# Two heads' value products, written to opposite halves of the partitions and issued in turn

**Trace summary.** How to read it: one execution, slowest core, us unless ns; L and a number is a source line. 1 busy time by engine, 2 the same in 40 slices (tenths; PEclk the granted TensorE clock), 3 DMA queues, 4 the chain that set the end, 5 groups by cost and what they waited for, 6 DMA issues and landing times.

```text
span 1509.4 us, 21954 instructions
## 1 busy us (share of the span) xinstructions
PE 1448.8 (96%) x8878; PEld 1271.4 (84%) x8878; DVE 1128.9 (75%) x1088; ACT 955.3 (63%) x1116; POOL 177.5 (12%) x133
## 2 busy tenths in 40 slices
PE   7999999999999999998999999999999999999995
PEld 7979988888889889998999777777777999977774
DVE  4766546666665666457776799999999876789996
ACT  5467446344354575355444698998999545479894
POOL 6200000000005000002000204122040300020400
PEclk9999999999999999998999999999999999999998
DMA  9217524555534065426666799999999866679993
GB/s 369 95 46 304 182 87 155 179 193 192 190 132 154 15 248 199 142 96 251 225 233 248 270 388 421 421 421 421 421 421 421 341 224 251 247 281 409 421 421 130
DMA packets 55138, 387.38 MB, mean 257 GB/s; under 512 B 6368, under 2 KB 6624, under 8 KB 9216
## 3 DMA queue, kind: packets, MB, share of 16 engines
q1 hardware_dynamic: 54112, 384.20, 65.0%
q10 hardware_dynamic: 432, 1.08, 0.2%
q0 software_dynamic: 496, 0.74, 0.1%
HBM read 383.90 MB, written 2.10 MB: 256 GB/s over the span
## 4 chain that ended last, share of the span: by engine, by line
PE 64%; DVE 26%; ACT 5%; issue 4%; DMA 0%; SPq 0%; ACTq 0%; DVEq 0%
DVE w_low L1302 15%; PE banks L1807 10%; PE banks L1808 10%; PE banks L1809 10%; PE banks L2144 7%; PE banks L1980 5%; PE banks L2146 5%; DVE low_more L1302 5%; PE banks L1805 4%; PE banks L1806 3%; PE banks L1982 3%; PE banks L2029 1%; ACT w_high L857 1%; DVE after_heads L1585 1%; PE banks L2015 1%
## 5 line engine op out<-in xcount | busy, mean ns | idle before, releaser
L1302 DVE TENSOR_TENSOR w_low<-raw,w_high 128x2048 fp32r<-128x2048 f32 x258 | 587.5, 2293 | 161.4 <-ACT w_high L857 161.2
L857 ACT ACTIVATE w_high<-raw 128x2048 fp32r<-128x2048 f32 x258 | 492.3, 1920 | 160.2 <-PE banks L1982 65.8
L1805 PE MATMUL banks<-w_high,rows 128*128 128x512 f32 (+1 forms) x424 | 161.6, 387 | 3.0 <-ACT after_heads L1126 2.5
L1806 PE MATMUL banks<-w_low,rows 128*128 128x512 f32 (+1 forms) x424 | 156.8, 376 | 0.0
L2144 PE MATMUL banks<-rows,w_high 128*128 128x320 f32 x544 | 142.5, 307 | 0.8 <-ACT rows L857 0.8
L2146 PE MATMUL banks<-rows,w_low 128*128 128x256 f32 x544 | 142.0, 278 | 0.0
L1807 PE MATMUL banks<-rows,w_high 128*128 128x256 f32 x480 | 137.3, 286 | 2.0 <-DVE rows L1303 2.0
L1807 PE MATMUL banks<-w_high,rows 128*128 128x256 f32 x480 | 137.5, 286 | 0.0
L1808 PE MATMUL banks<-rows,w_high 128*128 128x256 f32 x480 | 136.5, 284 | 0.0
L1809 PE MATMUL banks<-rows,w_low 128*128 128x256 f32 x480 | 136.5, 284 | 0.0
L1809 PE MATMUL banks<-w_high,rows 128*128 128x256 f32 x480 | 135.8, 283 | 0.0
(11 more groups left out here) (239 smaller groups left out, 3257.4 us busy)
## 6 DMA issues: line engine op xcount, KB each, us to landing
raw<-in_pieces_dram SPq DMA_DIRECT2D x291, 1024.0 KB, 7.6
raw_more<-in_pieces_dram SPq DMA_DIRECT2D x66, 1024.0 KB, 9.0
phase<-in_mem_dram SPq DMA_DIRECT2D x2, 1024.0 KB, 6.7
early<-in_constants_dram SPq DMA_DIRECT2D x1, 1088.0 KB, 13.9
h_res<-in_x_dram SPq DMA_DIRECT2D x2, 512.0 KB, 4.4
phase<-in_mix_norm_post_dram SPq DMA_DIRECT2D x2, 512.0 KB, 4.4
phase<-in_xa_norm_post_dram SPq DMA_DIRECT2D x2, 512.0 KB, 6.6
kept<-h_res SPq DMA_DIRECT2D x2, 512.0 KB, 3.1
```

Of the source, the lines that this page charges most:

```text
L857: return act.activation(out_, in_, ACT.Copy, scale=scale)
L1302: return dve.tensor_tensor(out_, in_, plain(high), ALU.subtract)
L1805: pe.matmul(dst, stay[0], move[0], start=start, stop=False, skip_group_check=True)
L1806: return pe.matmul(dst, stay[0], move[1], start=False, stop=stop, skip_group_check=True)
```

**Old kernel.**

- time, median of three (range): 1511.51 us (1510.5 to 1512.12)
- span of the profiled execution: 1509.4 us
- PE busy: 1448.8 us (96%)
- DVE, ACT busy: 1128.9 us (75%), 955.3 us (63%)
- L1917 (value products, 256 columns) x48: 14.8 us busy
- L1918 (value products, 128 columns) x48: 9.2 us busy

**Task.**

```python
def stick_breaking_attention(q, k, v):
    ...
        w = jnp.where(mask, jnp.exp(log_beta + later), 0.0)
        return jnp.einsum('bhqs,bhsd->bhqd', w.astype(v.dtype), v)
...
def forgetting_attention(q, k, v, log_f_cum):
    ...
        p = jax.nn.softmax(jnp.where(mask, logits, -jnp.inf), axis=-1)
        return jnp.einsum('bhqs,bhsd->bhqd', p.astype(v.dtype), v)
...
def hybrid_mixer(hn, w_in, b_forget, pool_w, pool_scale, w_out):
    ...
    return jnp.concatenate([sb, fox, pool], axis=-1) @ w_out
```

**Patch.** The forgetting head j now writes the half (j + 1) % 2, and the rows of `w_out` that belong to forgetting heads are exchanged in pairs to fit, on the host. The four value matmuls of a head number are issued as stick-breaking, forgetting (first keys), stick-breaking, forgetting (second keys). All waits of both kinds stand ahead of the first of them.

```diff
+def fox_halves_swapped(w_out):
+
+    w = w_out.copy()
+    pairs = w_out[MIX:2 * MIX].reshape(PAIRS, 2, HD, D)
+    w[MIX:2 * MIX] = pairs[:, ::-1].reshape(MIX, D)
+    return w
...
-                    "out": given["w_out"][layer], "xk": w_kv[:, 0:D], "xv": w_kv[:, D:],
+                    "out": fox_halves_swapped(given["w_out"][layer]), "xk": w_kv[:, 0:D], "xv": w_kv[:, D:],
...
-                        out_rows, pairs = own_rows(j), PAIRS * layer + j // 2
-                        for kind, b, wt, ready, moved, done in ((0, 7, sb_w, sb_wt, sb_mix, sb_out),
-                                                                (1, 6, fox_pT, fox_pt, fox_mix, fox_out)):
-                            pe.wait_ge(ready, n + 1)
-                            if j >= 2 and j % 2 == 0:
-                                pe.wait_ge(moved, pairs)
-                            o = head_bank(layer, b)[out_rows, :]
-                            v0, v1 = (vals[:, t, kind * MIX + j * HD:kind * MIX + (j + 1) * HD] for t in range(TT))
-                            pe.matmul(o[:, 0:SEQ], v0, wt[:, j % 2, 0:SEQ], start=True, stop=False, skip_group_check=True)
-                            pe.matmul(o[:, P:SEQ], v1, wt[:, j % 2, SEQ:TRI], start=False, stop=True,
-                                      skip_group_check=True).then_inc(done, 1)
+                        pairs = PAIRS * layer + j // 2
+                        pe.wait_ge(sb_wt, n + 1)
+                        pe.wait_ge(fox_pt, n + 1)
+                        if j >= 2 and j % 2 == 0:
+                            pe.wait_ge(sb_mix, pairs)
+                            pe.wait_ge(fox_mix, pairs)
+                        kinds = ((7, own_rows(j), sb_w, 0, sb_out), (6, own_rows(j + 1), fox_pT, MIX, fox_out))
+                        for t, cols, keys in ((0, slice(0, SEQ), slice(0, SEQ)), (1, slice(P, SEQ), slice(SEQ, TRI))):
+                            for b, out_rows, wt, at, done in kinds:
+                                ins = pe.matmul(head_bank(layer, b)[out_rows, cols], vals[:, t, at + j * HD:at + (j + 1) * HD],
+                                                wt[:, j % 2, keys], start=(t == 0), stop=(t == 1), skip_group_check=True)
+                                if t == 1:
+                                    ins.then_inc(done, 1)
```

**Forecast.** ScalarE and VectorE were taken to bind the heads, TensorE only each layer's end. There overlap, less the later start, gains 0.05 us a layer, 0.1 us for both: 1511.4 us, range 1510.0 to 1512.9.

**Outcome.** Change in run time: +0.14%.

The changed kernel takes 1513.66 us against 1511.61 us (medians of 20 runs each): ratio 1.0014, 95% interval 1.0008 to 1.002. It is slower by about 2.1 us. Ratios and intervals are worked out over the single runs, so they need not equal the quotient of two medians. The profiled execution grew as much, from 1509.4 to 1511.5 us.

What follows compares the result with a forecast made beforehand.

Steps and rivals of the forecast that it cites:

- the overlap: At each layer's last heads, opposite halves overlap: both kinds' products of a head take 0.86 us instead of 1.30 us.
- The loop: While the heads run, ScalarE and VectorE bind, every 4.73 us; value products ending sooner only give TensorE a longer pause.
- The sum: End of each layer's heads: head 5 ends near 104.70 + 0.86 = 105.56 against 105.61 us, gaining 0.05 us a layer.
- The later start: Joined waits start head 4 near 103.38 instead of 103.05 us, head 5 near 104.70 instead of 104.31; this takes the overlap's gain.
- The way to the other side: Halves do not overlap; projection starts 0.39 us later in each layer, time 1512.3 us, slower by less than 0.2%.

**Why the prediction was wrong.**

The prediction was 1511.4 us, no change that counts, with a range of 1510.0 to 1512.9 us; the kernel takes 1513.66 us against 1511.61, slower by 0.14% (0.08 to 0.2%), outside the range given.

**The main cause is TensorE's clock.** The granted clock fell from 1.00 to 0.50, from 2.4 to 1.2 GHz, at the end of the heads of both layers, in both profiled executions of the changed kernel; in the kernel before it stayed at 1.00 there. TensorE is there what the rest waits for: in layer 0 of the first profile the last head's products took 1.55 us instead of 0.87, and the projections started 0.21 us apart instead of 0.12, six in a row. With the changed kernel left as it is and its pauses filled with transposes that nobody reads, the clock stayed at 1.00 and the kernel took 1511.1 us, ratio 0.9996 to the one before. Filling the shorter pauses of the kernel before, whose clock was full, with six such transposes a layer instead of 18 moved nothing that can be told from noise (0.9998, 0.9989 to 1.0006).

The runs that were not profiled agree: the mean granted clock of a whole execution was 0.985 to 0.993 in the changed kernel (32 runs), 0.990 to 0.994 in the kernel before (56 runs) and 0.991 to 0.994 in the changed kernel with its pauses filled (11 runs).

That the pauses have a part in the fall is shown by filling them. That the overlap makes them long enough is argued: with opposite halves a head's value products take 0.87 us instead of 1.51, and from 96 to 104 us TensorE was busy for 4.42 us, before for 5.67. But with both kinds back in one half and the waits still joined, the clock fell in one layer of two, though TensorE had been busy for 6.18 of the 8 us ahead of that point in both layers. The total of the pauses doesn't decide it alone.

The Trainium skill says in "TensorE: Matmul & The Clock Gate", section "What's actually happening", that a gate sets the engine's clock by how busy it has been recently and that there are two levels. The traces agree on the two levels, 0.50 and 1.00, and the clock stayed at the upper one where the pauses were filled.

**The loop was read rightly.** That value products which end sooner lengthen TensorE's pauses there, and give no time, is what the trace shows: the pause ahead of the last head's running sums grew from 0.62 to 1.26 us.

**The step that failed comes after it: the pauses were taken to be free.** The sum added the last head's products at the speed of rows whose clock was 1.00, and had no term for the clock. In place of that the clock was at 0.50 where these products and the first projections ran, and that end of the heads cost 1.16 us in layer 0 and 0.39 us in layer 1 of the first profile, where a gain of 0.05 us in each was forecast.

**At full clock the overlap gives more than was thought.** The prediction set 0.86 us for a head against 1.30 before, a gain of 0.44 us. Counted from the start of the last head's products to the start of the projections, the kernel before took 1.44 us, and the changed kernel with its pauses filled 0.80 us, a gain of 0.64. The Trainium skill, "TensorE: Matmul & The Clock Gate", section "Part 3: Packing small matmuls — row/col tiling", says that matmuls on different column groups of the array run at once. The trace agrees, with the 0.87 us against 1.51 when both kinds write the same half.

**The later start was read rightly, and a little too small.** By the joined waits the products of the last two heads were to begin near 103.38 and 104.70 us, 0.33 and 0.39 later than before. Less the 0.2 us by which everything ran late already, they began at 103.38 and 104.78. The prediction had allowed 0.14 us from the last wait to the start for the one and only 0.07 for the other. So the later start costs 0.47 us, and at full clock the gain of 0.64 pays it back with 0.17 over: with the pauses filled the projections started that much sooner than before, counted from the last transposes. At half clock they started 0.51 and 0.36 us later.

**The way to the other side was the wrong one.** Halves that do not overlap were named, at 1512.3 us. They overlap. With both kinds put back in one half, which takes the overlap away, the kernel took 1512.64 us, ratio 1.0008 (0.9999 to 1.0018), close to what was named, though its clock had fallen in one layer too.

**The joined waits have a part.** With the overlap kept and the waits of the two kinds apart again, the kernel took 1510.62 us, ratio 0.9994 (0.9985 to 1.0003), though the clock fell in both layers of the profiled execution. With the halves swapped alone it took 1511.64 us (0.9996), with the clock fallen in both layers too. So a fallen clock needn't cost these 2 us. One account fits the traces: with the waits apart the first products start 0.74 us after the last transposes instead of 1.06, the last two heads follow without a pause, and overlapped at 1.2 GHz they take 3.02 us, close to the 2.70 us one after the other at 2.4 GHz. That this is why the loss goes is argued, not shown.

**What stays open.** The ends of the heads account for 1.55 us in one profiled execution of the changed kernel and 0.8 us in the other, while the medians differ by 2.1 and 2.5 us. In the four ends of heads that the two profiles show, a fall cost the more the later it came: at 2.02 us after the start of the last transposes 1.16 us, at 0.20 us ahead of it 0.17 us. The single runs spread from 1510.0 to 1517.8 us, those of the kernel before from 1509.4 to 1514.4; 13 of 32 took over 1514 us, of the kernel before 2 of 76. The longest had a mean clock of 0.985, the profiled one of the same series, at 1512.12 us, 0.989. The difference of 0.004 over 1513 us, doubled because the lower level takes away half, gives an estimate of some 12 us more at half clock; where they lie is not known, for no such execution was profiled. The second profiled execution of the changed kernel and those with the halves swapped alone and with the waits apart took 1512.12, 1512.22 and 1512.18 us, so the traces don't show what sets these kernels apart. Whether the kernel before also loses its clock at the end of the heads in some executions is not known either.

**What to carry to other kernels.**

Where an engine waits for others, making its work shorter can cost its clock, and with it time behind the pauses: look at the granted clock of the stretch that follows, where the engine becomes the one that is waited for. A set of waits joined for the sake of an overlap should be priced at both clocks; keeping each kind's own wait ahead of its own first product kept the overlap and lost nothing here that can be told from noise.

**What was not expected of the hardware.**

- The clock fell in the changed kernel though no pause of TensorE in the 8 us before was longer than 1.27 us, and with both kinds in one half though it had been busy for 6.18 of the 8 us before, more than in the kernel before (5.85). It fell in at least one layer in all kernels that lengthened the pauses, even where only the halves were swapped (0.50 from about 99.8 to 106.6 us), and in neither of the two whose pauses were filled.
- The two kinds overlap nearly as well in the old order: with the halves swapped alone a head took about 0.9 us in the loop, though each kind's four instructions stand in one go.
- A second fall, at the border of the layers, isn't tied to the change and moves the time nearly as much. From 430 to 460 us the granted clock was 0.89 in the kernel before and in the changed one, and 1.00 in three of the kernels tried; from the weight split near 431 us to the one near 508 us it took 77.07 us in the kernel before and 75.47 us in the same kernel with its pauses filled, though that filling lies in another stage. Single profiles of this kernel should not be compared by their spans without looking there.
